# A decoder step on eight cores: load, transpose and RMSNorm of each row slot moved inside the first gated-linear-attention head pass

## The chip, the cores and the metric

The kernel runs as one program on the 8 cores of one Trainium2 chip; the cores do not talk to each other. The metric is the device time of the slowest core in microseconds (us). Engines are called PE (matrix products and transposes), ACT (activations), DVE (vector), POOL (here it only issues the weight transfers) and SP (here it only issues transfers).

## The reference, cut to what matters

The model is one gated-linear-attention (GLA) layer, then one sliding-window attention layer, over prompt rows and a few sample rows. Only the front of the GLA layer is touched:

```python
def rmsnorm(x, g):
    x32 = x.astype(jnp.float32)
    y = x32 * lax.rsqrt(jnp.mean(x32 * x32, axis=-1, keepdims=True) + RMS_EPS)
    return (y * g.astype(jnp.float32)).astype(x.dtype)
...
    xn = rmsnorm(h, g_norm)
    proj = xn @ w_in
    q, k, v, r, glow = jnp.split(
        proj, [GLA_KEY_DIM, 2 * GLA_KEY_DIM, 2 * GLA_KEY_DIM + GLA_VALUE_DIM,
               2 * GLA_KEY_DIM + 2 * GLA_VALUE_DIM], axis=-1)
    logg = jax.nn.log_sigmoid((glow @ w_gate_up + b_gate).astype(jnp.float32)) / GLA_GATE_TEMP
```

`glow` has 16 columns; `w_gate_up` widens it to the 1024 gate columns (256 for each of 4 heads). The gates are summed along the rows and their exponentials scale q and k.

## The kernel before, in words

Each core handles 7 slots of 128 earlier prompt rows, for which only the recurrent state is wanted (part A, rows `rs0`), and then 10 slots that need everything: 9 of 128 prompt rows and slot 9 with 32 sample rows (part B, rows `rs1`). Each part begins with a load pass over all its slots, then a pass that makes `glow` for all slots, then four head passes.

The load pass (`load_transpose`) does for each slot: SP starts the transfer of 128 x 2048 floats into one of two buffers `xf`; ACT squares them and sums the squares (`Square`, the sum goes to `ss`); ACT casts them to bf16 in the single buffer `xb` (`Copy`); PE transposes `xb` in two halves of 8 tiles; DVE multiplies each half by the norm's weights into `xT`. The norm's factor `rs` is computed once after all slots by `RSTD`, which is an `Ln` and an `Exp` on ACT. `glow_for` then takes 16 products of `wglow` with `xT`, always in PSUM bank 4, and a copy, by turns on ACT and DVE.

A head pass (`head_passes`) first issues the weights of its q and k columns (`WLOAD`, on POOL), then runs three steps per slot:

- `G1(i)`: one product of `glowT` with `wgu` into bank 4 for even i and 5 for odd i, a DVE scale and bias, and `Exp` and `Ln` on ACT.
- `G2(i)`: the running sums of the gates as fp32 products, and `Exp` of them on ACT (4 instructions in part B, 2 in part A).
- `P1(i)`: the 16 accumulated products for q and k (512 columns in part B, 256 columns, k alone, in part A), then DVE scales with `rs` and the gates (3 instructions, or 1).

The order of the loop is `G1(i+2)`, `G2(i+1)`, `P1(i)`. After this QK pass come the V pass (`PV`, 16 products of 512 columns per slot; part B also transposes q and k, `TRQ`), the state pass (`ST`) and in part B the gate output pass (`RP_mm`, `RP_tr`).

The order within each engine is the order in which the Python code calls these helpers: every call appends to one instruction list per engine, with waits on counters of the other engines. `barrier()` makes PE, ACT, DVE and SP each wait for everything issued so far, weight transfers excepted. One stands in part B between the glow pass and the first head, because `ogT`, written in the gate output pass, lies on the memory of `xf` and `xb`.

Of the kernel before, what the change touches and what calls it, by code (L numbers as in the profile page):

```python
# [9 lines left out]
ALU = mybir.AluOpType  # L10
# [192 lines left out]
def build_program():  # L203
# [32 lines left out]
    with ExitStack() as st:  # L236
# [14 lines left out]
        rs2 = sbt("rs2", [128, 10], F32); rs3 = sbt("rs3", [128, 9], F32)  # L251
        ss0 = sbt("ss0", [128, 8], F32); ss1 = sbt("ss1", [128, 10], F32)
        ss2 = sbt("ss2", [128, 10, 4], F32); ss3 = sbt("ss3", [128, 9, 4], F32)
        b_rs0 = Buf("rs0"); b_rs1 = Buf("rs1"); b_rs2 = Buf("rs2"); b_rs3 = Buf("rs3")
        small = sbt("small", [128, 64], F32); b_small = Buf("small")
        ARENA = nc.sbuf_bytes_remaining - 1024
        ARENA = ARENA // 64 * 64
# [20 lines left out]
        def ACT(out, in_, func, R, W, **kw):  # L278
            S.op("act", lambda e: e.activation(out=out, in_=in_, func=func, **kw), R, W)  # L279
# [39 lines left out]
        def MEMSET(ap, val, W, eng="dve"):  # L319
            S.op(eng, lambda e: e.memset(ap, val), (), W)  # L320
# [77 lines left out]
        def tr_bank():  # L398
            trstate["n"] += 1
            return P_TR[trstate["n"] % 2]  # L400

        def load_transpose(slots, rs, ss, b_rs):
            n = len(slots)
            for idx, (slot, rows, T) in enumerate(slots):
                f = idx % 2
                S.dma("sp", xf[f][:T, :], rows, reads=[b_const], writes=[b_xf[f]])
                ACT(junk[:T, :], xf[f][:T, :], AF.Square, [b_xf[f]], [b_junk, b_rs], accum_out=ss[:T, slot:slot + 1])
                ACT(xb[:T, :], xf[f][:T, :], AF.Copy, [b_xf[f]], [b_xb])
                c0 = slot * 128
                for half in range(2):  # L410
                    pb = tr_bank()
                    pv = psb[pb][:, 0:8 * T].rearrange("p (a b) -> p a b", b=T)
                    for kk in range(8):
                        k = half * 8 + kk
                        TR(pv[:, kk, :], xb[:T, k * 128:(k + 1) * 128], [b_xb], [bps[pb]], inc=(kk == 7))
                    gb = gvec[:, 0, half * 8:(half + 1) * 8].unsqueeze(2).broadcast_to([128, 8, T])
                    TT(xT[:, half * 8:(half + 1) * 8, c0:c0 + T], pv, gb, ALU.mult, [bps[pb], b_const], [b_xT[slot]])
            RSTD(rs[:, 0:10 if rs is rs1 else 8], ss[:, 0:10 if ss is ss1 else 8], [b_rs], [b_rs])
# [17 lines left out]
        LN16 = -2.772588722239781  # L436
        P_SUB = (7, 5)

        def head_passes(h, slots, rs, b_rs, full, wq_parts, wv_part, wr_part):
            n = len(slots)  # L440

            def G1(i):
                slot, T, sample = slots[i]
                c0 = slot * 128
                gi = i % NG
                pb = 4 + (i % 2)
                MM(psum[pb][:T, 0:256], glowT[0:16, c0:c0 + T], wgu[:, h * 256:(h + 1) * 256], True, True, [b_glow[slot], b_wgu], [bps[pb]], True)
                STT(nl[gi][:T, :], psum[pb][:T, 0:256], rs[:T, slot:slot + 1], bgate[:T, h * 256:(h + 1) * 256], ALU.mult, ALU.add,
                    [bps[pb], b_rs, b_const], [b_nl[gi]])
                ACT(nl[gi][:T, :], nl[gi][:T, :], AF.Exp, [b_nl[gi]], [b_nl[gi]], scale=-1.0)  # L450
                ACT(nl[gi][:T, :], nl[gi][:T, :], AF.Ln, [b_nl[gi]], [b_nl[gi]], bias=1.0)

# [19 lines left out]
            def P1(i):  # L472
                slot, T, sample = slots[i]
                gi = i % NG
                c0 = slot * 128
                pb = P_PROJ[proj_bank()]
                wc, nco = (0, 512) if full else (256, 256)
                for k in range(16):
                    MM(psum[pb][:T, 0:nco], xT[:, k, c0:c0 + T], wt_qk[:, k, wc:wc + nco], k == 0, k == 15, [b_xT[slot], bw_qk], [bps[pb]], inc=(k == 15))
                rsc = rs[:T, slot:slot + 1]  # L480
                if full:
                    STT(qkd[:T, slot, 0, :], psum[pb][:T, 0:256], rsc, eb[i % 2][:T, 0, :], ALU.mult, ALU.mult, [bps[pb], b_rs, b_eb[i % 2]], [b_qkd[slot]])
                    STT(qkd[:T, slot, 1, :], psum[pb][:T, 256:512], rsc, eb[i % 2][:T, 1, :], ALU.mult, ALU.mult, [bps[pb], b_rs, b_eb[i % 2]], [b_qkd[slot]])
                    STT(qkd[:T, slot, 2, :], psum[pb][:T, 256:512], rsc, eb[i % 2][:T, 2, :], ALU.mult, ALU.mult, [bps[pb], b_rs, b_eb[i % 2]], [b_qkd[slot]])
                else:
                    STT(qkd[:T, slot, 2, :], psum[pb][:T, 0:256], rsc, eb[i % 2][:T, 2, :], ALU.mult, ALU.mult, [bps[pb], b_rs, b_eb[i % 2]], [b_qkd[slot]])

            wt_qk, bw_qk = WLOAD(wq_parts)
            G1(0)
            if n > 1:  # L490
                G1(1)
            G2(0)
            for i in range(n):
                if i + 2 < n:
                    G1(i + 2)
# [26 lines left out]
            def PV(i):  # L522
                slot, T, sample = slots[i]
                c0 = slot * 128
                pb = P_PROJ[proj_bank()]
                for k in range(16):
                    MM(psum[pb][:T, :], xT[:, k, c0:c0 + T], wt_v[:, k, :], k == 0, k == 15, [b_xT[slot], bw_v], [bps[pb]], inc=(k == 15))
                SCALE(v_s[:T, slot, :], psum[pb][:T, :], rs[:T, slot:slot + 1], [bps[pb], b_rs], [b_v[slot]])

            if full:  # L530
                TRQ(0)
# [10 lines left out]
            def RP_mm(i):  # L542
                slot, T, sample = slots[i]
                c0 = slot * 128
                ti = i % 2
                pb = P_PROJ[proj_bank()]
                for k in range(16):
                    MM(psum[pb][:T, :], xT[:, k, c0:c0 + T], wt_r[:, k, :], k == 0, k == 15, [b_xT[slot], bw_r], [bps[pb]], inc=(k == 15))
                ACT(srt[ti][:T, :], psum[pb][:T, :], AF.Silu, [bps[pb], b_rs], [b_srt[ti]], scale=rs[:T, slot:slot + 1])
                TT(ogt[ti][:T, :], v_s[:T, slot, :], srt[ti][:T, :], ALU.mult, [b_v[slot], b_srt[ti]], [b_ogt[ti]])  # L550

            def RP_tr(i):
# [67 lines left out]

        try:
            MEMSET(Sf[:], 0.0, b_Sf)
            MEMSET(ss0[:], 0.0, [b_rs0]); MEMSET(ss1[:], 0.0, [b_rs1]); MEMSET(ss2[:], 0.0, [b_rs2]); MEMSET(ss3[:], 0.0, [b_rs3])
            for i_ in range(2):
                MEMSET(sso[i_][:], 0.0, [b_sso[i_]])
            pre = [(p, xw[p * 128:(p + 1) * 128, :], 128) for p in range(7)]
            load_transpose(pre, rs0, ss0, b_rs0)
            for p in range(7):
                glow_for(p, 128)
            pslots = [(p, 128, False) for p in range(7)]  # L630
            for h in range(4):
# [38 lines left out]
            for blk in range(4):  # L670
# [396 lines left out]
```

How the kernel before makes its waits and increments, by code:

```python
        def replay(name, e):  # L120
            for waits, fn, inc in streams[name]:
                for key, val in waits:
                    e.wait_ge(sems[key], val)
                if fn is None:
                    continue
                ins = fn(e)
                if inc is not None:
                    ins.then_inc(sems[inc[0]], inc[1])
```

## Time and profile before

| | us |
|---|---|
| median of 3 runs | 2037.68 |
| runs | 2032.47 to 2043.95 |
| the profiled execution, its own time | 2030.05 |
| its span (slowest core, core 7) | 2028.5 |
| spans of the 8 cores | 2003.9 to 2028.5 |
| PE busy in the span | 1608.4 (79%) |
| DVE busy | 736.8 (36%) |
| ACT busy | 648.3 (32%) |

Times in the trace count from the span's start. A timeline row gives the start, the busy time, the engine, the line (often that of a helper), output and inputs, the count, and in brackets how long the engine sat idle before it and what ended the wait. Most buffers are slices of one tensor named arena, `ps` is PSUM. "Clock" is the granted clock of PE, a share of 2.4 GHz.

### The profile page before, as it was taken

What the parts mean: (1) busy time and instruction counts of PE and PEld (TensorE: products, weight loads), DVE (VectorE), ACT (ScalarE), POOL (GpSimd) and SP (SyncE); (2) the same over time, 40 slices, a digit from 0 to 9 for tenths busy, and PEclk for the clock granted to TensorE, in tenths of its full rate; (3) what the DMA queues carried; (4) which work ended last, traced back from release to release, by engine and by line L of the source; (5) the groups of instructions that cost most, each with busy time, mean ns of one, the idle gap of its engine ahead of it and who ended that gap; (6) DMA issues with size and microseconds to landing.
All of it is one profiled execution on the core that took longest, in us unless ns stands there. A gap on an engine that the chain in (4) does not pass through costs nothing.

```text
span 2028.5 us, 25665 instructions; the slowest of 8 cores (2003.9 to 2028.5 us)
## 1 busy us (share of the span) xinstructions
PE 1608.4 (79%) x8492; PEld 797.7 (39%) x8492; DVE 736.8 (36%) x1521; ACT 648.3 (32%) x1291; POOL 97.4 (5%) x132
## 2 busy tenths in 40 slices
PE   1689986599779868986996889762888797988996
PEld 1445553454335425432542444321343343434442
DVE  2232234333523443252334344422434526252125
ACT  3311113432632443163335322210333324232122
POOL 0000000000000000000000111100000000000000
PEclk9889887699879979996998999896879695978998
DMA  6542437304252322235141667515305132220765
GB/s 142 130 57 32 58 48 156 98 1 63 45 117 42 42 90 51 42 42 140 21 63 52 152 151 157 118 21 117 76 1 97 21 76 43 40 45 1 156 129 203
DMA packets 116409, 159.06 MB, mean 78 GB/s; under 512 B 5464, under 2 KB 90904, under 8 KB 112488
## 3 DMA queue, kind: packets, MB, share of 16 engines
q0 software_dynamic: 89200, 90.74, 27.3%
q1 hardware_dynamic: 25784, 65.55, 10.3%
q8 instruction: 71, 1.16, 0.2%
q10 hardware_dynamic: 1296, 1.13, 0.2%
q14 instruction: 58, 0.48, 0.1%
HBM read 202.72 MB, written 29.10 MB: 114 GB/s over the span
## 4 chain that ended last, share of the span: by engine, by line
PE 62%; DVE 11%; DMA 11%; issue 8%; ACT 6%; DVEq 1%; SPq 0%; ACTq 0%; POOL 0%; POOLq 0%
PE ps L272 60%; ACT arena L279 5%; DVE arena L296 5%; DVE arena L282 3%; PE ps L276 3%; DMA h1s<-arena 3%; DMA ssamp<-arena 2%; DVE arena L290 2%; DMA sb_wbuf<-w_out_a 2%; DMA arena<-xw 1%; DVE arena L305 1%; DMA arena<-st_in 1%; DMA arena<-cv 1%; DVEq L123 1%; DVE arena L596 1%
## 5 line engine op out<-in xcount | busy, mean ns | idle before, releaser
L272 PE MATMUL ps<-sb_wbuf,arena 128*128 128x512 bf16 (+2 forms) x5344 | 1190.3, 380 | 26.1 <-DVE arena L290 10.1
L272 PEld LDWEIGHTS ps<-sb_wbuf,arena 128*128 128x128 bf16 (+1 forms) x5344 | 527.2, 101 | 613.4 <-issue 94.7
L279 ACT ACTIVATE arena<-arena 128x256 f32<-128x256 f32 (+8 forms) x404 | 244.2, 607 | 620.7 <-DVE arena L282 237.8
L272 PE MATMUL ps<-arena 128*128 128x512 bf16 (+7 forms) x1224 | 235.6, 324 | 179.8 <-ACT arena L279 84.0
L279 ACT ACTIVATE arena<-ps 128x512 bf16<-128x512 f32 (+9 forms) x535 | 219.0, 445 | 336.8 <-PE ps L276 190.7
L276 PE MATMUL ps<-sb_ident,arena 128*128 128x128 bf16 (+1 forms) x1096 | 110.1, 242 | 166.1 <-ACT arena L279 79.7
L272 PEld LDWEIGHTS ps<-arena 128*128 128x128 bf16 (+3 forms) x1224 | 90.9, 112 | 315.7 <-issue 284.9
L282 DVE TENSOR_TENSOR arena<-arena 128x512 bf16<-128x512 bf16 (+2 forms) x220 | 91.7, 417 | 232.5 <-ACT arena L279 224.3
L276 PEld LDWEIGHTS ps<-sb_ident,arena 128*128 128x128 bf16 (+1 forms) x1096 | 83.4, 110 | 209.9 <-issue 188.3
L279 ACT ACTIVATE arena<-ps,sb_rs 128x512 bf16<-128x512 f32 (+1 forms) x110 | 75.5, 687 | 260.8 <-PE ps L272 260.3
L296 DVE SCALAR_TENSOR_TENSOR arena<-arena,ps 128x512 f32<-128x512 f32 x160 | 119.4, 746 | 93.8 <-PE ps L272 76.5
L282 DVE TENSOR_TENSOR arena<-ps,arena 128x512 f32<-128x512 f32 (+3 forms) x148 | 82.8, 560 | 191.7 <-PE ps L272 139.3
L279 ACT ACT_TABLE_LOAD x81 | 103.9, 1283 | 150.7 <-PE ps L272 90.0
L290 DVE TENSOR_SCALAR arena<-ps,sb_rs 128x512 bf16<-128x512 f32 (+2 forms) x80 | 59.6, 749 | 249.5 <-PE ps L272 249.5
L296 DVE SCALAR_TENSOR_TENSOR arena<-ps,sb_rs,arena 128x256 bf16<-128x256 f32 (+1 forms) x148 | 71.4, 482 | 208.5 <-PE ps L272 200.2
L282 DVE TENSOR_TENSOR arena<-ps,sb_gvec 128x512 bf16<-128x512 bf16 (+3 forms) x110 | 89.0, 809 | 57.8 <-PE ps L276 50.1
L272 PE MATMUL ps<-arena,sb_glac 128*128 128x256 f32 (+1 forms) x216 | 76.2, 471 | 16.3 <-ACT arena L279 16.3
L106 POOL DMA_DIRECT2D sb_wbuf<-w_in_a x48 | 42.2, 880 | 971.5 <-PE ps L276 461.1
L272 PEld LDWEIGHTS ps<-arena,sb_glac 128*128 128x128 f32 (+1 forms) x216 | 39.8, 212 | 31.1 <-issue 22.3
L272 PEld LDWEIGHTS ps<-sb_segi,arena 128*128 128x128 f32 (+1 forms) x272 | 49.1, 226 | 7.3 <-issue 1.6
L305 DVE COPY arena<-ps 128x512 bf16<-128x512 bf16 (+5 forms) x116 | 41.4, 360 | 15.0 <-ACT arena L279 11.1
L296 DVE SCALAR_TENSOR_TENSOR arena<-ps,sb_rs,sb_bgate 128x256 f32<-128x256 f32 x68 | 31.9, 475 | 39.5 <-PE ps L272 39.5
(39 smaller groups left out, 366.5 us busy)
## 6 DMA issues: line engine op xcount, KB each, us to landing
sb_wbuf<-w_in_a POOLq DMA_DIRECT2D x24, 1024.0 KB, 9.0
arena<-xw SPq DMA_DIRECT2D x16, 1024.0 KB, 7.5
sb_wbuf<-w_in_b POOLq DMA_DIRECT2D x16, 1024.0 KB, 8.5
sb_wbuf<-w_in_a POOLq DMA_DIRECT2D x24, 512.0 KB, 5.7
arena<-xw SPq DMA_DIRECT2D x36, 256.0 KB, 4.3
arena<-st_in SPq DMA_DIRECT2D x16, 512.0 KB, 5.4
ssamp<-arena SPq DMA_DIRECT2D x16, 512.0 KB, 3.2
sb_wbuf<-w_out_a POOLq DMA_DIRECT2D x8, 1024.0 KB, 10.5
```

What stands on the lines that cost most here:

```text
L106: (waits, lambda e, o=out, i=in_: e.dma_start(out=o, in_=i), (key, 16)))
L123: e.wait_ge(sems[key], val)
L272: S.op("pe", lambda e: e.matmul(out, lhsT=lhsT, rhs=rhs, start=start, stop=stop), R, W, inc)
L276: S.op("pe", lambda e: e.transpose(out=out, in_=in_, identity=idn_ap), list(R) + [b_const], W, inc)
L279: S.op("act", lambda e: e.activation(out=out, in_=in_, func=func, **kw), R, W)
L282: S.op(eng, lambda e: e.tensor_tensor(out=out, in0=in0, in1=in1, op=op), R, W)
L290: S.op(eng, lambda e: e.tensor_scalar(out=out, in0=in0, scalar1=s1, scalar2=s2, op0=op0, **kw), R, W)
L296: S.op("dve", lambda e: e.scalar_tensor_tensor(out=out, in0=in0, scalar=scalar, in1=in1, op0=op0, op1=op1, **kw), R, W)
L305: S.op(eng, lambda e: e.tensor_copy(out=out, in_=in_), R, W)
L596: S.op("dve", lambda e, dc=dc: e.tensor_copy(out=Sb[:, dc, :], in_=Sf[:, h, dc, :]), [b_Sf[h]], [b_Sb[dc]])
```

## The change

The load of a slot is now a function `LT` for one slot, with its own `RSTD` and its own `glow_for` behind it. The first head pass of each part calls it through a hook `pre`: for slots 0, 1 and 2 ahead of `G1(0)`, and for slot i+3 at the top of round i. The norm's factors get one dependency object per slot. In part B the barrier moves behind the last `P1` of the first head (`post1`), and the `gon` transfer and two copies of the state (`Sb`) now come ahead of the loads. Heads 1 to 3 are as before.

```diff
-        def load_transpose(slots, rs, ss, b_rs):
...
+        def LT(idx, slot, rows, T, rs, ss, b_rs):
+            f = idx % 2
+            S.dma("sp", xf[f][:T, :], rows, reads=[b_const], writes=[b_xf[f]])
+            ACT(junk[:T, :], xf[f][:T, :], AF.Square, [b_xf[f]], [b_junk, b_rs[slot]], accum_out=ss[:T, slot:slot + 1])
+            ACT(xb[:T, :], xf[f][:T, :], AF.Copy, [b_xf[f]], [b_xb])
+            c0 = slot * 128
+            for half in range(2):
+                pb = tr_bank()
+                pv = psb[pb][:, 0:8 * T].rearrange("p (a b) -> p a b", b=T)
+                for kk in range(8):
+                    k = half * 8 + kk
+                    TR(pv[:, kk, :], xb[:T, k * 128:(k + 1) * 128], [b_xb], [bps[pb]], inc=(kk == 7))
+                gb = gvec[:, 0, half * 8:(half + 1) * 8].unsqueeze(2).broadcast_to([128, 8, T])
+                TT(xT[:, half * 8:(half + 1) * 8, c0:c0 + T], pv, gb, ALU.mult, [bps[pb], b_const], [b_xT[slot]])
+            RSTD(rs[:T, slot:slot + 1], ss[:T, slot:slot + 1], [b_rs[slot]], [b_rs[slot]])
+            glow_for(slot, T)
...
             wt_qk, bw_qk = WLOAD(wq_parts)
+            if pre is not None:
+                for i_ in range(3):
+                    pre(i_)
             G1(0)
             if n > 1:
                 G1(1)
             G2(0)
             for i in range(n):
+                if pre is not None and i + 3 < n:
+                    pre(i + 3)
                 if i + 2 < n:
                     G1(i + 2)
                 if i + 1 < n:
                     G2(i + 1)
                 P1(i)
+            if post1 is not None:
+                post1()
...
-            pre = [(p, xw[p * 128:(p + 1) * 128, :], 128) for p in range(7)]
-            load_transpose(pre, rs0, ss0, b_rs0)
-            for p in range(7):
-                glow_for(p, 128)
...
-            main = [(i, xrows(i), slotT(i)) for i in range(10)]
-            load_transpose(main, rs1, ss1, b_rs1)
-            for i in range(10):
-                glow_for(i, slotT(i))
-            barrier()
...
+                            pre=(lambda i: LT(i, i, xrows(i), slotT(i), rs1, ss1, b_rs1)) if h == 0 else None,
+                            post1=barrier if h == 0 else None)
```

## Rows read from the trace of the kernel before

**Rows 1.** Stretches: load and first QK pass, parts A and B.

```profile
core 7: us, PE busy (x) PEld busy (x) DVE busy (x) ACT busy (x) POOL busy (x), PEclk, DMA share, GB/s
28.00:83.60 55.60, 21.90 (x224) 19.12 (x225) 17.97 (x17) 29.28 (x28) 2.63 (x3) 1.00 0.89 203
83.60:110.70 27.10, 24.60 (x162) 19.76 (x163) 5.83 (x13) 8.51 (x28) 0.00 (x0) 0.81 0.01 2
337.00:397.18 60.18, 27.52 (x312) 23.79 (x309) 24.40 (x27) 33.79 (x32) 0.87 (x1) 0.62 0.44 128
397.18:455.44 58.26, 55.44 (x250) 29.88 (x250) 17.69 (x39) 19.55 (x60) 0.00 (x0) 0.91 0.08 23
```

**Rows 2.** Timeline, part A's load pass and glow pass.

```profile
36.05 1.22 DVE L282 TENSOR_TENSOR arena<-ps,sb_gvec 128x1024 bf16<-128x1024 bf16 x1 [0.17 <-DVE arena L282]
...
45.60 1.91 ACT L279 ACTIVATE arena<-arena 128x2048 bf16<-128x2048 f32 x1 [2.84 <-DMA arena<-xw]
...
49.65 1.87 PE L276 MATMUL ps<-sb_ident,arena 128*128 128x128 bf16 x16 [4.78 <-ACT arena L279]
...
52.17 1.22 DVE L282 TENSOR_TENSOR arena<-ps,sb_gvec 128x1024 bf16<-128x1024 bf16 x1 [0.17 <-DVE arena L282]
...
71.07 1.88 PE L272 MATMUL ps<-arena,sb_wglow 128*16 128x128 bf16 x16
...
77.32 1.05 PE L272 MATMUL ps<-arena,sb_wglow 128*16 128x128 bf16 x16 [0.51 <-ACT arena L279]
```

**Rows 3.** Timeline, part A's first QK pass.

```profile
83.61 0.37 PE L272 MATMUL ps<-sb_wgu,arena 16*128 16x256 bf16 x2 [0.51 <-ACT arena L279]
...
87.99 0.17 ACT L279 ACTIVATE arena<-ps 128x2 f32<-128x2 f32 x1 [0.26 <-PE ps L272]
...
90.33 3.57 PE L272 MATMUL ps<-sb_wbuf,arena 128*128 128x256 bf16 x16
...
93.84 0.39 PE L272 MATMUL ps<-sb_wgu,arena 16*128 16x256 bf16 x1
...
95.81 0.43 ACT L279 ACTIVATE arena<-ps 128x256 f32<-128x256 f32 x2
...
100.47 0.28 PE L272 MATMUL ps<-sb_wgu,arena 16*128 16x256 bf16 x1
```

**Rows 4.** Timeline, start of part B's load pass, and its short slot 9.

```profile
337.78 3.71 ACT L279 ACTIVATE arena<-arena 128x2048 bf16<-128x2048 f32 x2 [7.37 <-PE ps L276]
...
339.94 1.05 PE L276 MATMUL ps<-sb_ident,arena 128*128 128x128 bf16 x16 [2.26 <-ACT arena L279]
...
342.06 1.22 DVE L282 TENSOR_TENSOR arena<-ps,sb_gvec 128x1024 bf16<-128x1024 bf16 x1 [0.17 <-DVE arena L282]
...
380.54 0.42 DVE L282 TENSOR_TENSOR arena<-ps,sb_gvec 128x256 bf16<-128x256 bf16 x1 [0.53 <-DVE arena L282]
```

**Rows 5.** Timeline, part B's first QK pass.

```profile
397.18 0.37 PE L272 MATMUL ps<-sb_wgu,arena 16*128 16x256 bf16 x2 [0.65 <-ACT arena L279]
...
403.07 0.37 PE L272 MATMUL ps<-sb_wgu,arena 16*128 16x256 bf16 x1 [1.00 <-ACT arena L279]
...
405.53 1.40 ACT L279 ACTIVATE arena<-ps 128x256 f32<-128x256 f32 x4 [0.49 <-PE ps L272]
...
405.94 5.36 PE L272 MATMUL ps<-sb_wbuf,arena 128*128 128x512 bf16 x16
...
411.23 0.28 PE L272 MATMUL ps<-sb_wgu,arena 16*128 16x256 bf16 x1
...
441.74 0.28 PE L272 MATMUL ps<-sb_wgu,arena 16*32 16x256 bf16 x1
...
455.62 1.62 DVE L296 SCALAR_TENSOR_TENSOR arena<-ps,sb_rs,arena 32x256 bf16<-32x256 f32 x3 [1.90 <-PE ps L272]
```

**Rows 6.** Clock in the middle of part B's load pass (columns of rows 1).

```profile
350.00:370.00 20.00, 7.46 (x64) 6.51 (x64) 9.80 (x8) 15.76 (x13) 0.00 (x0) 0.50 0.76 244
```

**Rows 7.** ACT grouped by line and operation, 20 to 122 us.

```profile
L279 ACT ACT_TABLE_LOAD x1 | 1.3, 1283 | 28.2 <-DMA arena<-xw 28.2
```

More of the change, by code:

```diff
@@ L253, in build_program @@
         ss2 = sbt("ss2", [128, 10, 4], F32); ss3 = sbt("ss3", [128, 9, 4], F32)
-        b_rs0 = Buf("rs0"); b_rs1 = Buf("rs1"); b_rs2 = Buf("rs2"); b_rs3 = Buf("rs3")
+        b_rs0 = [Buf(f"rs0_{i}") for i in range(8)]; b_rs1 = [Buf(f"rs1_{i}") for i in range(10)]; b_rs2 = Buf("rs2"); b_rs3 = Buf("rs3")
         small = sbt("small", [128, 64], F32); b_small = Buf("small")
@@ L400, in tr_bank @@
             return P_TR[trstate["n"] % 2]
-        def load_transpose(slots, rs, ss, b_rs):
[L403 to L418, printed above, removed]
+        def LT(idx, slot, rows, T, rs, ss, b_rs):
[14 more added lines that the diff above has]
+            glow_for(slot, T)
         def glow_for(slot, T):
@@ L437, in build_program, with head_passes @@
         P_SUB = (7, 5)
-        def head_passes(h, slots, rs, b_rs, full, wq_parts, wv_part, wr_part):
+        def head_passes(h, slots, rs, b_rs, full, wq_parts, wv_part, wr_part, pre=None, post1=None):
             n = len(slots)
@@ L448, in G1 @@
                 STT(nl[gi][:T, :], psum[pb][:T, 0:256], rs[:T, slot:slot + 1], bgate[:T, h * 256:(h + 1) * 256], ALU.mult, ALU.add,
-                    [bps[pb], b_rs, b_const], [b_nl[gi]])
+                    [bps[pb], b_rs[slot], b_const], [b_nl[gi]])
                 ACT(nl[gi][:T, :], nl[gi][:T, :], AF.Exp, [b_nl[gi]], [b_nl[gi]], scale=-1.0)
@@ L481, in P1 @@
                 if full:
-                    STT(qkd[:T, slot, 0, :], psum[pb][:T, 0:256], rsc, eb[i % 2][:T, 0, :], ALU.mult, ALU.mult, [bps[pb], b_rs, b_eb[i % 2]], [b_qkd[slot]])
-                    STT(qkd[:T, slot, 1, :], psum[pb][:T, 256:512], rsc, eb[i % 2][:T, 1, :], ALU.mult, ALU.mult, [bps[pb], b_rs, b_eb[i % 2]], [b_qkd[slot]])
-                    STT(qkd[:T, slot, 2, :], psum[pb][:T, 256:512], rsc, eb[i % 2][:T, 2, :], ALU.mult, ALU.mult, [bps[pb], b_rs, b_eb[i % 2]], [b_qkd[slot]])
+                    STT(qkd[:T, slot, 0, :], psum[pb][:T, 0:256], rsc, eb[i % 2][:T, 0, :], ALU.mult, ALU.mult, [bps[pb], b_rs[slot], b_eb[i % 2]], [b_qkd[slot]])
+                    STT(qkd[:T, slot, 1, :], psum[pb][:T, 256:512], rsc, eb[i % 2][:T, 1, :], ALU.mult, ALU.mult, [bps[pb], b_rs[slot], b_eb[i % 2]], [b_qkd[slot]])
+                    STT(qkd[:T, slot, 2, :], psum[pb][:T, 256:512], rsc, eb[i % 2][:T, 2, :], ALU.mult, ALU.mult, [bps[pb], b_rs[slot], b_eb[i % 2]], [b_qkd[slot]])
                 else:
-                    STT(qkd[:T, slot, 2, :], psum[pb][:T, 0:256], rsc, eb[i % 2][:T, 2, :], ALU.mult, ALU.mult, [bps[pb], b_rs, b_eb[i % 2]], [b_qkd[slot]])
+                    STT(qkd[:T, slot, 2, :], psum[pb][:T, 0:256], rsc, eb[i % 2][:T, 2, :], ALU.mult, ALU.mult, [bps[pb], b_rs[slot], b_eb[i % 2]], [b_qkd[slot]])
             wt_qk, bw_qk = WLOAD(wq_parts)
+            if pre is not None:
+                for i_ in range(3):
+                    pre(i_)
             G1(0)
@@ L527, in PV @@
                     MM(psum[pb][:T, :], xT[:, k, c0:c0 + T], wt_v[:, k, :], k == 0, k == 15, [b_xT[slot], bw_v], [bps[pb]], inc=(k == 15))
-                SCALE(v_s[:T, slot, :], psum[pb][:T, :], rs[:T, slot:slot + 1], [bps[pb], b_rs], [b_v[slot]])
+                SCALE(v_s[:T, slot, :], psum[pb][:T, :], rs[:T, slot:slot + 1], [bps[pb], b_rs[slot]], [b_v[slot]])
             if full:
@@ L548, in RP_mm @@
                     MM(psum[pb][:T, :], xT[:, k, c0:c0 + T], wt_r[:, k, :], k == 0, k == 15, [b_xT[slot], bw_r], [bps[pb]], inc=(k == 15))
-                ACT(srt[ti][:T, :], psum[pb][:T, :], AF.Silu, [bps[pb], b_rs], [b_srt[ti]], scale=rs[:T, slot:slot + 1])
+                ACT(srt[ti][:T, :], psum[pb][:T, :], AF.Silu, [bps[pb], b_rs[slot]], [b_srt[ti]], scale=rs[:T, slot:slot + 1])
                 TT(ogt[ti][:T, :], v_s[:T, slot, :], srt[ti][:T, :], ALU.mult, [b_v[slot], b_srt[ti]], [b_ogt[ti]])
@@ L622, in build_program @@
             MEMSET(Sf[:], 0.0, b_Sf)
-            MEMSET(ss0[:], 0.0, [b_rs0]); MEMSET(ss1[:], 0.0, [b_rs1]); MEMSET(ss2[:], 0.0, [b_rs2]); MEMSET(ss3[:], 0.0, [b_rs3])
+            MEMSET(ss0[:], 0.0, b_rs0); MEMSET(ss1[:], 0.0, b_rs1); MEMSET(ss2[:], 0.0, [b_rs2]); MEMSET(ss3[:], 0.0, [b_rs3])
             for i_ in range(2):
                 MEMSET(sso[i_][:], 0.0, [b_sso[i_]])
-            pre = [(p, xw[p * 128:(p + 1) * 128, :], 128) for p in range(7)]
-            load_transpose(pre, rs0, ss0, b_rs0)
-            for p in range(7):
-                glow_for(p, 128)
             pslots = [(p, 128, False) for p in range(7)]
@@ L633, in build_program @@
                             [(w_in_a[:, 1024 + 256 * h:1024 + 256 * (h + 1)], 256)],
-                            (w_in_a[:, 2048 + 512 * h:2048 + 512 * (h + 1)], 0), None)
+                            (w_in_a[:, 2048 + 512 * h:2048 + 512 * (h + 1)], 0), None,
+                            pre=(lambda p: LT(p, p, xw[p * 128:(p + 1) * 128, :], 128, rs0, ss0, b_rs0)) if h == 0 else None)
             stop_check('p0')
-            main = [(i, xrows(i), slotT(i)) for i in range(10)]
-            load_transpose(main, rs1, ss1, b_rs1)
-            for i in range(10):
-                glow_for(i, slotT(i))
-            barrier()
             mslots = [(i, slotT(i)) for i in range(10)]
@@ L650, in build_program @@
                             (w_in_a[:, 2048 + 512 * h:2048 + 512 * (h + 1)], 0),
-                            (w_in_a[:, 4096 + 512 * h:4096 + 512 * (h + 1)], 0))
+                            (w_in_a[:, 4096 + 512 * h:4096 + 512 * (h + 1)], 0),
+                            pre=(lambda i: LT(i, i, xrows(i), slotT(i), rs1, ss1, b_rs1)) if h == 0 else None,
+                            post1=barrier if h == 0 else None)
                 S.dma("sp", sfin_o[h].rearrange("(c p) e -> p c e", p=128), Sf[:, h], reads=[b_Sf[h]])
@@ L705, in build_program @@
                 o_evac2(*pend2.pop())
-            S.op("dve", lambda e: e.reduce_sum(out=ss1[:, 0:10], in_=ss2[:, :, :], axis=AX.X), [b_rs2], [b_rs1])
-            RSTD(rs2[:, 0:10], ss1[:, 0:10], [b_rs1], [b_rs2])
+            S.op("dve", lambda e: e.reduce_sum(out=ss1[:, 0:10], in_=ss2[:, :, :], axis=AX.X), [b_rs2], b_rs1)
+            RSTD(rs2[:, 0:10], ss1[:, 0:10], b_rs1, [b_rs2])
             barrier()
```

## The prediction

> **What bounds the kernel now.** I read the table of stretches first, then the timeline of each. The change touches four stretches: the load pass and the first QK pass of part A and of part B [rows 1]. In the load passes no engine is full: in part B PE is busy 27.5 of 60.2 us and ACT 33.8. In the QK passes PE is: 55.4 of 58.3 us. So the load pass has room on PE, and laying P1 into it looks like a gain. Whether it is one depends on what a round waits for, and this I read from the timelines. There the load pass is a pipeline: ACT squares and casts a slot as soon as its transfer has landed (the releaser of the row at 45.60 is the transfer), while PE and DVE still work on the slot before [rows 2]. No product of another stage stands between two slots.
>
> **The new order closes a ring.** In the new round i, PE has in this order: transposes of slot i+3, its glow products, G1(i+2), G2(i+1), P1(i). ACT has: square and cast of slot i+3, its factor, perhaps its glow copy, the Exp and Ln of G1(i+2), the Exp of G2(i+1). Each engine keeps its order. So the square of slot i+4 waits for the Exp of G1(i+2) and G2(i+1), these wait for the product of G1(i+2), this stands on PE behind the glow products of slot i+3, these wait for DVE's second half, this for the transposes, these for the cast of slot i+3, and this came after the Exps of the round before. All of it lies end to end. I price one turn, from one G1 product to the next.
>
> **Part A, one turn.** From G1 until ACT is free: 93.84 to 96.24 = 2.4 us [rows 3]. Square and cast until the transposes start: 45.60 to 49.65 = 4.05. Transposes until the end of DVE's second half: 49.65 to 53.39 = 3.74, at PE's slow pace. Handover to PE 0.15 (an estimate from the gaps of the same kind). Glow products 1.88 slow or 1.05 fast [rows 2]. The copy of glow with its handovers, 0.5, counts only where G1 uses bank 4 too, one turn of three. Sum slow: 12.2 and once 12.7, three turns 37.1 us. Fast: the transposes until DVE's end take 339.94 to 343.28 = 3.34 [rows 4], so a turn is 11.0 and three are 33.5. I take the middle, 35.3, as the turn has both pauses and dense stretches.
>
> **Part A, the sum.** The first transposes start at 33.53, since DVE's second half ends at 37.27 [rows 2] and 3.74 lies ahead of that. Glow of slot 0: 37.42 to 39.30, its copy on ACT until 39.65. Slot 1: +4.05 +3.74 +0.15 +1.88 = 49.5. Slot 2 is cast by then, so +3.74 +0.15 +1.88 +0.4 gives G1(0) at 55.7, against 83.61 before: 27.9 us are won here. ACT is free 4.55 later (88.16 less 83.61) at 60.3 [rows 3]. One more slot load, +4.05 +3.74 +0.15 +1.88 +0.5, gives G1(2) at 70.6. Three turns: G1(5) at 105.9. From there the round is the old one: G1(5) to the end of P1(6) took 100.47 to 110.7 = 10.2 [rows 1, 3], plus 0.8, half of what a slow first P1 costs (3.57 slow; fast it would be about half). End 116.9 against 110.7: **+6.2 us**. All slow: +9.9; all fast, the start too: +0.4.
>
> **Part B, one turn.** P1 has twice the columns. Until P1 starts, 2.87 us pass from G1 (403.07 to 405.94), and P1 took 5.36, its first half slow and the rest fast [rows 5]. P1 in the new round follows a like stretch, so I take this row: 8.2 us. ACT's side would be 3.86 (to 406.93) + 4.05 = 7.9, so the two are close and PE decides. Then transposes to DVE's end 3.34 (P1 has just raised the pace), 0.15, glow 1.47 (middle), copy 0.5 in half of the turns: 13.4 us. The old round was (441.74 - 411.23)/6 = 5.09, to which load pass and glow added 60.2/10 = 6.0 per slot [rows 1, 5]: 11.1 together.
>
> **Part B, the sum.** The first transposes are as before; DVE ends at 339.6, one step (1.22 + 0.17) ahead of the chain that follows the row at 339.94 [rows 4]. Glow of slot 0 ends at 340.8. Slot 1 is cast at 339.7 (with 337.78 the start of two instructions of 1.9), so it follows on PE: +3.74 +0.15 +1.88 +0.4, 347.0. Slot 2: +4.05 +3.74 +0.15 +1.88 +0.5 gives G1(0) at 357.3 against 397.18: 39.9 us won. ACT is free 5.75 later (402.93), and slot 3 adds 10.3: G1(2) at 373.4, against 403.07. Then six turns, 80.4; less 1.6 for slot 9, whose two DVE steps take 0.42 instead of 1.22 [rows 4]: G1(8) at 452.2. Then 8.16 (a round with a slow start, 403.07 to 411.23) and the last 13.7 (441.74 to 455.44): 474.1. The barrier, now behind P1(9), makes PE wait for DVE's three scales, which ended at 457.24, 1.8 after the last product, where the V pass used to follow at once: +1.9 with the handover. Before, it cost next to nothing, as G1(0) needed the last glow copy anyway. End 476.0 against 455.4: **+20.6 us**.
>
> **Bounds of part B.** All fast: ACT sets the turn, 3.35 (part A's 2.4, less its 0.43 of Exps, plus part B's 1.40 [rows 3, 5]) + 4.05 + 3.34 + 0.15 + 1.05 + 0.25 = 12.2; with a start 1.7 earlier, a first old round of 5.1 and 0.4 less from slot 9 the end is at about 463, +8. All slow: P1 takes twice 3.57 = 7.1 (twice part A's columns), the turn is 2.87 + 7.1 + 3.74 + 0.15 + 1.88 + 0.25 = 16.0, and the end is at about 492, +37. In the middle of the load pass, with PE busy 37% of the time, the clock row shows 0.50, that is 1.2 GHz; in the QK pass it is mostly full, 2.4 GHz [rows 1, 6]. The new round keeps PE busy some 60% at the full clock and 85% at half, between the two.
>
> **What costs nothing, with its cover.** The extra factors, two instructions of 0.2 us for each of 17 slots instead of two for each part, run on ACT while it waits for the glow chain; uncovered they would be 6 us in all. Transfers: before, the square at 45.60 still sat 2.84 us idle for its transfer [rows 2]; now a buffer comes free a turn of some 12 us before its next slot is wanted, and the wait is gone. This gain is in the sum already, which has no such wait. `gon` and the two `Sb` copies move ahead and wait for nothing. POOL's list is unchanged; the weights of P1 were issued long before. The later weight loads and the sample states shift with their passes.
>
> **A rule against this change.** In the rows ACT did squares, casts, Ln and Exp of part A with one table load, 1.28 us [rows 7]. The Trainium skill, "ScalarE: Activation LUTs", section "Table sets: the hidden batching unit", says to batch activations by table set, and each new round mixes squares and casts with Exp and Ln. If these needed two sets, 11 turns with two loads of 1.28 us would add 28 us. The rows speak against it, so the sum has no such term.
>
> **Rivals.** (1) *Clock stays full*: the interleaved products keep PE busy, and every step runs at its fast row. Then +0.4 and +8: 2046. For it: 60% busy; against it: the pauses of 2 and 4 us in each turn. The Trainium skill, "TensorE: Matmul & The Clock Gate", section "What's actually happening", says that slow is the default and activity releases it; no row here shows this round. (2) *Clock falls to half throughout*: +9.9 and +37: 2084. For it, the row at 0.50; against it, P1 is the longest dense stretch and should raise the clock. (3) *Faster: the ring does not close*, since ACT's squares and casts get ahead of the Exps. Then PE alone sets the turn: part B 3.34 + 0.15 + 1.05 + 0.25 and the old round of 5.09 = 9.9, part A some 7.6 (its old round, (100.47 - 93.84)/2 = 3.3, holds a part of slow clock), and the starts lose some 4 us twice: about -20, 2018. It decides from a turn below (110.7 - 11.0 - 70.6)/3 = 9.7 us in part A and (455.4 - 1.9 - 21.9 + 1.6 - 373.4)/6 = 10.0 in part B. Against it: the code lists ACT's work in the order told above, and even at full clock, without G2's 1.40, part B's ring is 10.8. (4) *Table loads*, as above: +28 more, 2093.
>
> **The numbers.** +6.2 + 20.6 = 26.8. The profiled execution took 2030.05 (span 2028.5 and 1.6 around it), so it would take 2057; the median of the runs is 7.6 above it, so I forecast 2037.7 + 26.8 = **2065 us**. Chances: the mixed clock as priced 0.58, (1) 0.17, (2) 0.15, (3) 0.06, (4) 0.04. Range 2045 to 2084, from rival 1 to rival 2; the rest is left out. A measurement here can tell some 0.5%, 10 us. (1) lies at +8, so half of it falls within that: same 0.11 with some room for (3), faster 0.06, slower 0.83.
>
> **What the new profile would show.** The first QK pass of part A ends near 117 instead of 110.7, that of part B some 27 us later than 455. In between ACT's squares wait for nothing of a transfer, but start right behind an Exp; PE's transposes wait for ACT's cast, its glow products for DVE's second half, its G1 for the copy in every other turn. Turns of 11 to 12.5 us in part A and 12.2 to 16 in part B; one table load in part A. Behind the first head all stretches keep their length. I am wrong if turns are below 10 us, or if a square starts before the Exps of the round before; if the turn is right and the sum is off, it is the clock.

## The result, and the profile after

The changed kernel takes 2067.34 us in the median of 9 runs, the kernel before 2035.77 in 10 runs beside it. The ratio is 1.0137 with a 95% interval of 1.0103 to 1.0172: the change makes the kernel slower by 1.4%, some 28 us. The forecast was 2065. Two of the nine, at 2228 and 2234, were disturbed runs of a kind that the kernel before shows too; the ratio leaves them out, and the median of the other seven is 2061.9.

The profile shown is of the slowest core, which is core 6 here and was core 7 before. So I compare lengths inside each core, not clock times. Two lengths hold all that the change touches: **A** from the first transposes to the first V scale on DVE, and **B** from part B's first transposes to the first transposes of q. As medians over the eight cores:

| | A | B | from A's end to B's start |
|---|---|---|---|
| before | 79.9 | 120.4 | 221.2 |
| changed | 86.9 | 140.6 | 221.3 |

A grew by 7.0 us and B by 20.2, together 27.2, and the stretch between them kept its length. 27.2 of 2036 us is a ratio of 1.0134, well inside the measured interval of 21 to 35 us. The timed loss so needs no other place, but the interval is too wide to rule one out: in the two executions traced, the stretch behind B was 1563.3 us before and 1569.7 after (medians of the cores), and in the later runs below it was 1565.0 to 1572.6. With one trace of the kernel before I can't tell whether these 6 us are chance; that execution, at 2030.05, lay 5.7 us below its kernel's median.

The table of stretches of the changed kernel: part A's start up to the first turn, its three turns, its tail, then the same of part B (columns as in [rows 1], a tail ends with the V pass or with the barrier).

```profile
31.44:67.73 36.29, 17.29 (x136) 14.68 (x137) 11.23 (x12) 14.87 (x24) 2.64 (x3) 1.00 0.91 192
67.73:104.16 36.43, 27.03 (x165) 20.58 (x166) 10.52 (x13) 15.99 (x28) 0.00 (x0) 0.79 0.23 85
104.16:115.05 10.89, 10.89 (x85) 9.30 (x86) 2.33 (x5) 3.05 (x11) 0.00 (x0) 0.93 0.08 32
...
341.32:379.80 38.48, 18.20 (x140) 15.39 (x138) 12.95 (x16) 13.47 (x23) 0.88 (x1) 0.50 0.41 112
379.80:458.80 79.00, 55.82 (x336) 35.29 (x343) 25.22 (x39) 36.88 (x69) 0.00 (x0) 0.78 0.12 44
458.80:482.34 23.54, 21.05 (x89) 10.65 (x92) 6.63 (x14) 5.16 (x16) 0.87 (x1) 0.89 0.00 1
```

Two things are to be seen. In part B's six turns PE is busy 55.8 of 79.0 us and ACT 36.9: neither is full, as a ring has it. And PE's busy time in B is 95.1 us in all (18.2, 55.8 and 21.1), against 83.9 before between the same two marks on the same core, for the same instructions; the same work ran at a lower clock. On the other seven cores too the clock in the six turns was 0.78, and the turns took 78.3 to 79.0 us.

One turn of part B in the timeline of the changed kernel, from one G1 product to the next:

```profile
379.80 0.37 PE L272 MATMUL ps<-sb_wgu,arena 16*128 16x256 bf16 x1 [0.51 <-ACT arena L279]
...
380.85 0.93 ACT L279 ACTIVATE arena<-arena 128x256 f32<-128x256 f32 x2 [1.20 <-DVE arena L296]
...
382.26 1.40 ACT L279 ACTIVATE arena<-ps 128x256 f32<-128x256 f32 x4 [0.49 <-PE ps L272]
383.05 4.62 PE L272 MATMUL ps<-sb_wbuf,arena 128*128 128x512 bf16 x15 [0.24 <-issue]
383.55 1.91 ACT L279 ACTIVATE arena<-arena 128x2048 bf16<-128x2048 f32 x1
...
385.44 1.91 ACT L279 ACTIVATE arena<-arena 128x2048 bf16<-128x2048 f32 x1
...
387.51 1.06 PE L276 MATMUL ps<-sb_ident,arena 128*128 128x128 bf16 x16
...
387.78 1.66 DVE L296 SCALAR_TENSOR_TENSOR arena<-ps,sb_rs,arena 128x256 bf16<-128x256 f32 x3 [7.03 <-ACT sb_rs L279]
389.41 1.22 DVE L282 TENSOR_TENSOR arena<-ps,sb_gvec 128x1024 bf16<-128x1024 bf16 x1
390.81 1.22 DVE L282 TENSOR_TENSOR arena<-ps,sb_gvec 128x1024 bf16<-128x1024 bf16 x1 [0.17 <-DVE arena L282]
392.18 1.75 PE L272 MATMUL ps<-arena,sb_wglow 128*16 128x128 bf16 x16 [3.61 <-DVE arena L282]
393.87 0.39 PE L272 MATMUL ps<-sb_wgu,arena 16*128 16x256 bf16 x1
```

The square of slot 4 starts at 383.55, behind the last Exp (382.26 + 1.40, with the usual small overlap) and behind nothing else; its transfer had landed long before. The cast ends at 387.3, P1 ends at 387.5, and the transposes follow at once. Then PE sits idle for 3.61 us until DVE has finished both halves, makes the glow products at a mostly slow pace (1.75 us, where the fast row has 1.05), and G1 comes 14.07 us after the G1 before.

Not all turns are like this one. The six on core 6 took 14.1, 12.6, 14.0, 14.5, 13.9 and, with the short slot 9, 10.0 us. In the second and the last, P1 ran fast (3.4 us for the 15 of its 16 products that are recorded), and there the transposes waited 1.5 us for ACT's cast.

### The profile page after: what moved, and what is told of

It is laid out like the page before. It is cut to its first block, busy times and chain, and to the rows that moved or that the text cites. A ratio compares the mean times of both kernels' runs of the same rounds, so it can differ in the third digit from the quotient of the medians.

```text
span 2071.4 us, 25521 instructions; the slowest of 8 cores (2036.9 to 2071.4 us)
## 1 busy us (share of the span) xinstructions
PE 1633.7 (79%) x8350; PEld 816.4 (39%) x8492; DVE 737.9 (36%) x1521; ACT 651.7 (31%) x1321; POOL 97.2 (5%) x132
## 3 DMA queue, kind: packets, MB, share of 16 engines
q1 hardware_dynamic: 25784, 65.55, 10.5%
## 4 chain that ended last, share of the span: by engine, by line
PE 61%; DVE 14%; issue 9%; DMA 9%; ACT 6%; DVEq 1%; SPq 0%; ACTq 0%; POOLq 0%; another core or an unknown queue 0%; POOL 0%
PE ps L272 59%; ACT arena L279 5%; DVE arena L296 5%; DVE arena L282 4%; PE ps L276 2%; DVE arena L290 2%; DMA h1s<-arena 2%; DMA ssamp<-arena 2%; DMA sb_wbuf<-w_out_a 1%; DMA arena<-st_in 1%; DVEq L123 1%; DVE arena L305 1%; DMA arena<-xw 1%; DMA arena<-cv 1%; DMA arena<-h1s 1%
## 5 line engine op out<-in xcount | busy, mean ns | idle before, releaser
L272 PEld LDWEIGHTS ps<-sb_wbuf,arena 128*128 128x128 bf16 (+1 forms) x5344 | 535.0, 103 | 631.9 <-issue 151.4
L279 ACT ACTIVATE arena<-arena 128x256 f32<-128x256 f32 (+9 forms) x404 | 244.4, 607 | 623.0 <-DVE arena L282 241.2
L272 PE MATMUL ps<-arena 128*128 128x65 bf16 (+10 forms) x1196 | 229.4, 322 | 181.6 <-ACT arena L279 86.4
L279 ACT ACTIVATE arena<-ps,sb_rs 128x512 bf16<-128x512 f32 (+1 forms) x110 | 75.5, 686 | 265.6 <-PE ps L272 261.8
L272 PE MATMUL ps<-arena,sb_glac 128*128 128x256 f32 (+1 forms) x216 | 84.0, 512 | 15.7 <-ACT arena L279 15.7
L272 PE MATMUL ps<-arena,sb_wglow 128*16 128x128 bf16 (+1 forms) x272 | 28.7, 290 | 40.9 <-DVE arena L282 40.9
L272 PEld LDWEIGHTS ps<-arena,sb_glac 128*128 128x128 f32 (+1 forms) x216 | 44.1, 234 | 33.0 <-issue 24.2
```

Of the source, the lines that this page charges most:

```text
L272: S.op("pe", lambda e: e.matmul(out, lhsT=lhsT, rhs=rhs, start=start, stop=stop), R, W, inc)
```

## The experiments

Each is read by A and B. "Changed" is the kernel of the diff. Where no ratio of times is given, only the lengths are read.

### Square almost left out

The square reads 8 of the 2048 columns, and the factor's scale is set to match, so this kernel leaves most of the norm's sum out.

```diff
-            ACT(rs_ap, ss_ap, AF.Ln, R, W, scale=1.0 / D, bias=EPS)
+            ACT(rs_ap, ss_ap, AF.Ln, R, W, scale=(1.0 / 8 if isinstance(R[0].name, str) and (R[0].name.startswith('rs0') or R[0].name.startswith('rs1_')) and len(R) == 1 else 1.0 / D), bias=EPS)
...
-            ACT(junk[:T, :], xf[f][:T, :], AF.Square, [b_xf[f]], [b_junk, b_rs[slot]], accum_out=ss[:T, slot:slot + 1])
+            ACT(junk[:T, 0:8], xf[f][:T, 0:8], AF.Square, [b_xf[f]], [b_junk, b_rs[slot]], accum_out=ss[:T, slot:slot + 1])
```

> The Square of each slot reads 8 of its 2048 columns, so about 1.7 us of ACT work per slot is left out (the factors are then means over 8 columns); all else as in the changed kernel. Lengths as medians over the cores: A, from the first transposes to the first V scale on DVE (before 79.9, changed 86.9), and B, from part B's first transposes to the first transposes of q (before 120.4, changed 140.6). Theory, the ring: in part A ACT's square lies in every turn and in slots 1 and 3 of the start, 5 x 1.7, so A 78.4 and turns of 10.4 instead of 12.1. In part B the transposes of four turns start right behind P1 and not behind the cast, so only slots 2 and 3 and two turns get shorter: B about 134, not less than 132. Rival, ACT sets every turn in both parts: B 127. Rival, only PE's clock counts: both lengths stay within 2 us.

A came out at 78.3, as the ring has it (78.4), and two of part A's turns on core 6 at 10.5 and 11.0 (changed: 12.0 and 12.5); a third took 9.2. B fell to 137.1, by 3.5 us and not by 6.6. Both rivals are out: it is far from 127, so ACT does not set every turn of part B, and A moved by 8.6, so the clock is not all. The direction of the asymmetry was right, its size in part B was not. The start gave all of it: from the first transposes to G1(2) it went from 38.5 to 35.1 us (median of the cores), the 2 x 1.7 of slots 2 and 3. The turns gave next to nothing: on core 6 the four in which P1 ended last stayed at 13.9, 14.0, 14.6 and 13.9 (changed: 14.1, 14.0, 14.5, 13.9), and the two in which the cast had ended last, from which I expected 1.7 each, went only from 12.6 to 11.8 and from 10.0 to 9.8. Where ACT was shortened, P1 was next in line after less than 1 us.

### Filler products in PE's pause

```diff
             RSTD(rs[:T, slot:slot + 1], ss[:T, slot:slot + 1], [b_rs[slot]], [b_rs[slot]])
+            if slot >= 3 and T == 128:
+                for kk in range(16):
+                    MM(psum[6 + slot % 2][:, 0:128], xb[:, kk * 128:(kk + 1) * 128], ident[:, :], kk == 0, kk == 15, [b_xb, b_const], [bps[6 + slot % 2]], inc=(kk == 15))
             glow_for(slot, T)
```

> The changed kernel with 16 more products of 128 columns per slot from slot 3 on, put on PE between the transposes and the glow products, where PE stands idle 2.0 to 3.6 us for DVE; their result goes to a free PSUM bank and is not used. They test the clock term. If the granted clock follows PE's activity and the pauses keep it down, the turns shorten: part B's from 13.8 to about 12.5 (B 133), part A's from 12.1 to about 11.5 (A 85). Rival, the ring has no clock term worth naming: A 87 and B 141 as they were. If the fillers run beyond the pause they add up to 0.9 us a turn.

More work on PE made A and B shorter: A 83.8, B 130.4. Part B's six turns on core 6 took 68.7 us where they took 79.0. In the stretches of the kernel with fillers:

```profile
377.87:446.58 68.71, 46.34 (x417) 31.19 (x423) 25.32 (x39) 36.20 (x69) 0.00 (x0) 0.99 0.15 51
```

The granted clock is 0.99 there, against 0.78 in the changed kernel's six turns. PE is busy for 46.3 us instead of 55.8, though it does more. One turn from its timeline:

```profile
389.67 0.28 PE L272 MATMUL ps<-sb_wgu,arena 16*128 16x256 bf16 x1
389.88 1.13 PE L272 MATMUL ps<-arena,sb_glac 128*128 128x256 f32 x4
...
396.68 1.05 PE L276 MATMUL ps<-sb_ident,arena 128*128 128x128 bf16 x16 [1.85 <-ACT sb_rs L279]
397.57 1.06 PE L272 MATMUL ps<-sb_ident,arena 128*128 128x128 bf16 x16
400.16 1.05 PE L272 MATMUL ps<-arena,sb_wglow 128*16 128x128 bf16 x16 [1.54 <-DVE arena L282]
401.72 0.26 PE L272 MATMUL ps<-sb_wgu,arena 16*128 16x256 bf16 x1 [0.51 <-ACT arena L279]
```

Every step is at its fast row. P1 is done early, and now the transposes wait 1.85 us for ACT's cast: with the clock full, ACT's side sets the turn, 12.05 us here. That is the bound that the prediction gave for this case, 12.2.

One core of this run, core 4, is the exception: its B is 137.3, its six turns took 75.5 us, and the granted clock in them was 0.83. In part A the three turns took 33.1 to 34.5 us at a clock of 0.80 to 0.90 (changed: 34.4 to 36.4 us, at 0.64 to 0.83).

The same kernel, timed:

> The kernel with the filler products again, now timed. Its lengths were A 83.8 and B 130.4, together 13.3 us under the changed kernel's 86.9 and 140.6, and still 13.9 over those of the kernel before. If the stretches outside A and B are untouched, the time is 14 us over the kernel before: ratio 1.007, where the changed kernel has 1.014. Rival, more work on PE costs elsewhere (other cores' clock): ratio 1.014 or more.

The ratio is 1.0097, interval 1.0059 to 1.0135, with A 84.4 and B 130.4. This holds the 1.007 that the lengths give, but its upper end also touches the changed kernel's 1.0137; the lengths are the finer measure, and by them 13 of the 27 us are gone. On three of the cores B was 136.1 to 137.5 in this run, with 75.6 to 76.2 us for the six turns and a clock of 0.83 or 0.84 in them. So over both runs 12 of 16 cores held 0.99 and took 68.7 us, and 4 did not: the fillers do not hold the clock up in every case, and the turns are short just where it holds. That speaks for the clock as what the fillers work through.

### All loads first

```diff
-                for i_ in range(3):
+                for i_ in range(n):
                     pre(i_)
...
-                if pre is not None and i + 3 < n:
-                    pre(i + 3)
```

> The per-slot load with its glow step, as changed, but for all slots ahead of G1(0), so that nothing of the QK pass stands between. It splits the loss into the chaining of load and glow, and the interleaving with the QK rounds. Ring theory: even without the QK rounds PE's glow products stand before the next transposes, and a glow copy on ACT before the next square, so slots cost 5.7 and 9.9 us by turns: A 83.6 (before 79.9, changed 86.9), B 133 (before 120.5, changed 140.7). Rival, only the interleaving with Exp and Ln hurts: A 80, B 121 to 123.

A 82.0, B 130.4. So the loss has two parts. Making glow per slot, with the next slot's transposes behind it on PE and every other next square behind its copy on ACT, costs 2.1 us in part A and 10.0 in part B (2.2 of it the moved barrier), with nothing of the QK pass in between. Laying it between the QK rounds adds 4.9 and 10.2. I had put the first part at 3.7 and 12.6, and by the rival it would have been 0 to 3. The two costs of a slot, by turns, stand in the timeline (core 1, part B): 9.97 us where the next square had to wait for the glow copy on ACT, 5.69 where it had not. Both parts hold a share of the clock, which this run doesn't separate.

```profile
344.47 1.89 PE L276 MATMUL ps<-sb_ident,arena 128*128 128x128 bf16 x16
...
354.44 1.87 PE L276 MATMUL ps<-sb_ident,arena 128*128 128x128 bf16 x16 [4.20 <-ACT sb_rs L279]
...
360.13 1.84 PE L276 MATMUL ps<-sb_ident,arena 128*128 128x128 bf16 x16
```

### Glow copies on DVE only

```diff
-            CP(glowT[0:16, c0:c0 + T], psum[pb][0:16, 0:T], [b_p4a], [b_glow[slot]])
+            CP(glowT[0:16, c0:c0 + T], psum[pb][0:16, 0:T], [b_p4a], [b_glow[slot]], eng="dve")
```

> The changed kernel with every copy of glow on DVE, where half of them stood on ACT ahead of the next square. It prices the one coupling in the start that could be undone without a new order. Ring theory: in part A the square of slot 1 no longer waits for slot 0's chain, about 4 us; the turns stay (G1 still waits for the copy where it shares bank 4). A 86.9 becomes 82.9. In part B the square of slot 2 is freed in the same way: B 140.6 becomes 136.6. Which engine copies v in the V pass shifts by one place, which costs nothing by itself. Rival, the start is set by PE's order or the transfers: A and B within 1 us of 86.9 and 140.6.

B 137.1, by 3.5 shorter, where 4.0 was expected. A read 85.7, but the measure slipped: the copies take turns between ACT and DVE over the whole program, so now the first V scale stands on ACT and the first one on DVE is that of slot 1, 3.47 us later (116.78 and 120.25 on core 6). By the first V scale A is 82.2, against 82.9 expected; the stretch behind it, 218.1 instead of 221.3, says the same.

### Without the barrier

`og_deps` hands the wait to the instructions that write `ogT`: they wait for what had been issued up to there, and nothing else does.

```diff
+            def og_deps():
+                snap = {k: c for k, c in S.cnt.items() if k in ("e_pe", "e_act", "e_dve", "d_xf0", "d_xf1")}
+                for b in b_ogT:
+                    b.r = dict(snap)
...
-                            post1=barrier if h == 0 else None)
+                            post1=og_deps if h == 0 else None)
```

> The changed kernel without the barrier behind part B's first QK pass; instead the writers of ogT carry the dependency on the last readers of xf and xb themselves, so the order stays safe and nothing waits at that place. Theory: the transposes of q follow P1(9) at once, the 2.2 us that PE sat idle there go, B 140.6 becomes 138.4, A stays 86.9. Rival, the wait moves to the next instruction that needs DVE's scales: B shortens by less than 0.5, or the V pass behind it gets longer by as much.

B 138.3, A 86.7. Ahead of the transposes of q stands, in the changed kernel and then in this one:

```profile
482.34 0.61 PE L276 MATMUL ps<-sb_ident,arena 128*128 128x128 bf16 x8 [2.19 <-DVE arena L296]
```

```profile
472.37 7.19 PE L272 MATMUL ps<-sb_wbuf,arena 128*128 128x512 bf16 x31
479.49 0.62 PE L276 MATMUL ps<-sb_ident,arena 128*128 128x128 bf16 x8
```

The idle 2.19 us are gone and do not come back behind it, where V products follow 3.8 us apart as before. Its three times spread too far (2058.59 to 2237.12) to show 2 us; the lengths do.

### The ring opened by order alone

The load is split in three: `pre[0]` is transfer, square, cast and factor, `pre[1]` transposes and norm products, `pre[2]` the glow step.

```diff
-                for i_ in range(3):
-                    pre(i_)
+                for i_ in range(3):
+                    pre[0](i_)
+                    pre[1](i_)
+                pre[0](3)
+                for i_ in range(3):
+                    pre[2](i_)
...
                 if pre is not None and i + 3 < n:
-                    pre(i + 3)
+                    pre[1](i + 3)
                 if i + 2 < n:
                     G1(i + 2)
                 if i + 1 < n:
                     G2(i + 1)
                 P1(i)
+                if pre is not None and i + 4 < n:
+                    pre[0](i + 4)
+                if pre is not None and i + 3 < n:
+                    pre[2](i + 3)
```

> The ring is opened by order alone, with the same instructions: in round i the transposes of slot i+3 come first (its cast was made in the round before), then G1(i+2), G2(i+1), P1(i), and only behind them the square and cast of slot i+4 and the glow products of slot i+3. Ring theory: a round costs what ACT or PE has to do in it, 6 to 7 us in part A (transfers of 5.5 to 7 us a slot permitting) and about 8.5 in part B, so A 55 to 62 and B about 97; the time falls by some 45 us under the kernel before, ratio about 0.978. Rival, interleaving costs by itself (contention, clock): A and B stay above those of the kernel before.

Faster than the kernel before: ratio 0.9917, interval 0.9889 to 0.9945, A 73.5 and B 109.0. But the gain is 17 us by the ratio, 18 by the lengths, and not 45. The timeline (core 3, part B) says why:

```profile
380.62 1.05 PE L276 MATMUL ps<-sb_ident,arena 128*128 128x128 bf16 x16 [1.27 <-ACT sb_rs L279]
...
382.73 1.23 DVE L282 TENSOR_TENSOR arena<-ps,sb_gvec 128x1024 bf16<-128x1024 bf16 x1 [0.17 <-DVE arena L282]
...
383.87 0.47 DVE L296 SCALAR_TENSOR_TENSOR arena<-ps,sb_rs,sb_bgate 128x256 f32<-128x256 f32 x1
384.44 0.93 ACT L279 ACTIVATE arena<-arena 128x256 f32<-128x256 f32 x2 [3.42 <-DVE arena L296]
```

ACT sits idle for 3.42 us until DVE has scaled G1, and that scale stands on DVE behind the two norm products of the slot whose transposes were put first. A smaller ring was left: cast, transposes, norm products, scale of G1, Exps, next cast, some 9.3 to 10.7 us a turn. The granted clock in these turns was 0.90 on this core and 0.83 to 0.90 on all.

### The smaller ring opened too

Against the kernel just above:

```diff
             for i in range(n):
-                if pre is not None and i + 3 < n:
-                    pre[1](i + 3)
                 if i + 2 < n:
                     G1(i + 2)
                 if i + 1 < n:
                     G2(i + 1)
+                if pre is not None and i + 3 < n:
+                    pre[1](i + 3)
                 P1(i)
                 if pre is not None and i + 4 < n:
                     pre[0](i + 4)
                 if pre is not None and i + 3 < n:
                     pre[2](i + 3)
```

At the start `pre[2]` of a slot follows `pre[1]` of the next, `pre[0](3)` comes behind `G2(0)`, and the barrier is replaced as above.

> The pipelined order again, mended where its trace showed a smaller ring (the scale of G1(i+2) stood on DVE behind both norm products of slot i+3, 3.2 us): a round is now G1(i+2), G2(i+1), transposes of slot i+3, P1(i), square and cast of slot i+4, glow products of slot i+3. The first square and cast of slot 3 come behind G2(0), glow of slots 0 and 1 stands behind the transposes of slots 1 and 2, and the barrier is replaced by dependencies of ogT. Ring theory: in part B a round falls from 9.4 to 10.7 us to what PE has to do, 7.3 to 8.5, B from 109 to 96 to 99; in part A from 8.9 to about 6.5 to 7.5, and ACT no longer waits for the fourth transfer before the glow copies, A from 73.5 to 65 to 68. The time is 45 us under the changed kernel's 2067 plus what these give, about 2001, ratio to before 0.981 to 0.985. Rival, the rounds of the pipelined kernel are set by something else (clock, transfers): A and B stay within 3 us of 73.5 and 109.

The ratio is 0.9779, interval 0.9730 to 0.9827: 1991.55 us. A 64.1, B 90.6; the two lengths together are 45.6 us under those of the kernel before, which is a ratio of 0.9776. B went further than the 96 to 99 expected, but not through its rounds: from the second on they last 7.5 and 8.1 us, within the 7.3 to 8.5 of the expectation, and the first took 11.5 to 12.5. What I had not counted is the start: the way from the first transposes to G1(2) fell from 25.6 to 19.1 us (medians of the cores). A round of the new kernel:

```profile
362.01 0.26 PE L272 MATMUL ps<-sb_wgu,arena 16*128 16x256 bf16 x1 [1.11 <-DVE arena L305]
...
362.95 0.93 ACT L279 ACTIVATE arena<-arena 128x256 f32<-128x256 f32 x2 [1.85 <-DVE arena L296]
...
363.53 1.05 PE L276 MATMUL ps<-sb_ident,arena 128*128 128x128 bf16 x16
...
364.42 3.62 PE L272 MATMUL ps<-sb_wbuf,arena 128*128 128x512 bf16 x16
365.05 1.91 ACT L279 ACTIVATE arena<-arena 128x2048 bf16<-128x2048 f32 x1
...
367.97 1.06 PE L272 MATMUL ps<-arena,sb_wglow 128*16 128x128 bf16 x16
...
369.54 0.26 PE L272 MATMUL ps<-sb_wgu,arena 16*128 16x256 bf16 x1 [0.51 <-ACT arena L279]
```

Transposes, P1 and glow products stand on PE with no wait between them, all at the fast pace, and the only idle time of PE is 0.5 to 1.1 us for the glow copy. ACT squares (365.05) while P1 runs. The granted clock from the second turn on was 1.00 on all eight cores. In part A one square still sat idle for its transfer on five of the eight cores, by 0.6 to 3.5 us.

## Why the prediction was right

The order closes a ring: **right**. The squares start behind the Exps, the transposes behind cast or P1, the glow products behind DVE. That the ring was the cause, and not the mere mixing, is shown by the two pipelined kernels: same work, nearly the same mixture, and in the second 73 us less than the changed kernel, by the two ratios (1.0137 and 0.9779) and by the lengths (227.5 and 154.7), some 2 of which are the barrier's. With the ring went the pauses, and the clock in part B's turns rose from 0.78 to 0.83 to 0.90 in the first of them and to 1.00, the first turn apart, in the second; how much of the 73 us came by the clock was not measured apart.

The terms, on core 6, against the sum:

| | predicted | measured |
|---|---|---|
| A: first transposes to G1(2) | 37.1 | 36.3 |
| A: three turns | 35.3 | 36.4 |
| A: G1(5) to the end of P1(6) | 11.0 | 10.9 |
| B: first transposes to G1(2) | 37.6 | 38.5 |
| B: six turns, the last short | 78.8 | 79.0 |
| B: G1(8) to the end of P1(9) | 21.9 | 21.4 |
| B: barrier | 1.9 | 2.2 |
| A and B together, median of the cores | +26.8 | +27.2 |

Some of these are right partly by luck. Part B's turns were priced alike, 13.4 us each and 11.8 for the last. The first five took 69.0 us, 2.0 more than priced, and the last 10.0, 1.8 less; the sum hides both. In part B I also left out that DVE's three scales of P1, 1.66 us, stand ahead of the norm products when the transposes follow P1 at once: from transposes to DVE's end it took 4.5 us (387.51 to 392.03) and not 3.34. And P1 ran in some 4.7 us in that turn and in some 3.6 in two others, not 5.36. The errors have opposite signs. At part B's start the first glow products were slow, 1.86 us and not the 1.05 that I took. And the two ends given for part A don't follow from the terms shown: slow turns (+1.8) and a wholly slow P1 (+0.8) over the middle make +8.8, not +9.9, and fast turns, a fast P1 and a fast start make about -1, not +0.4. Neither changes what was forecast.

PE and ACT near each other in part B, 8.2 and 7.9 us: **right**. The turn shown has both ends within 0.2 us of each other. P1 ended last in four turns of core 6, the cast in two, and taking 1.7 us from ACT gained 1 us in all six together.

Rival 1, the clock stays full: **not what happened, but rightly priced**. The granted clock was 0.78 in part B's turns. When the fillers raised it to 0.99, B became 10.0 longer than before (priced +8) and A 3.9 (priced +0.4; there the turns of the start were left slow). So about half of the loss, 13.3 of 27.2 us, went when the clock rose. The other 13.9 stayed with part B's turns at 0.99; 2.2 of them are the barrier's, and part A's turns, at 0.80 to 0.90, and the starts still hold a share of slow clock. I had not said that the one could be taken away by adding work. The Trainium skill, "TensorE: Matmul & The Clock Gate", section "What's actually happening", has activity releasing the clock; the run with fillers agrees, 0.99 against 0.78.

Rival 2, half clock throughout: did not occur; of part B's six turns on core 6 four had a slow P1 and two a fast one. Rival 3, squares ahead of the Exps: did not occur in the changed kernel, but it is what the second pipelined kernel does on purpose. It was priced at -20 with the load chain kept whole; with the glow products moved behind P1 as well it gave -45.6. Rival 4, table loads: part A of the changed kernel has one table load still.

```profile
L279 ACT ACT_TABLE_LOAD x1 | 1.3, 1283 | 26.1 <-DMA arena<-xw 26.1
```

What was said to cost nothing cost nothing that can be seen: the extra factors run while ACT waits for DVE (the row at 380.85 comes after such a wait), and the stretch between A and B, 221.3 us, is that of before. For the stretch behind B the one trace of before leaves 6 us open, as said above.

What stays open: why the fillers failed to hold the clock on one core of the first run and three of the second, and how the loss divides between the length of the ring and the clock that its pauses cost.

## What to carry to other kernels

When a stage is laid into the loop of another, write down for each engine the order of one round and look for a cycle that passes through several of them; a round can't be shorter than the sum of its steps, whatever the engines' shares of busy time say. Such a cycle is opened by order alone: put the producer's first step (here square and cast) at the end of the round before, and the consumer's short steps ahead of the producer's long ones on every engine, DVE too. Laid in with both cycles closed, the idea lost 1.4%; with the larger one open it gained 0.8%, with both 2.2%.

## What the runs showed of the hardware

Adding 16 products a round to PE's pause took 13 us off the kernel's A and B. On 12 of 16 cores the granted clock in part B's turns went from 0.78 to 0.99, and on core 6 PE's busy time fell from 55.8 to 46.3 us with more instructions; on the other 4 cores the clock reached only 0.83 or 0.84 and some 7 of the 10 us gained in these turns were missing. In this loop, which PE does not fill, its pace depended on the pauses: 0.78 with them, up to 0.99 with fillers in them, 1.00 where the order had closed them.
